# A transformer layer with a table of 16,384 experts: order of the work around the one-hot stage, and u rests moved to GpSimd

## What was changed

Six things are moved. TensorE transposes the gathered tiles' tokens in two turns, with the modulation products between them, into banks 2 and 3 both times; the turn of the modulation rows goes to bank 6 and the last slot transposes to bank 7. ScalarE makes the rounded u of blocks 0 and 1 ahead of the sums of the last head but one, and copies the second tile's tokens later. GpSimd makes the rests of u 0 and 1 before the last head's look-up, and not in the middle of it. VectorE does the weighting, w rest and v rest of block 1 ahead of block 0's row sums, and ScalarE its w and v copies ahead of block 0's coefficients. GpSimd makes the u rests of blocks 4 to 8 too (it made that of block 3 before), each behind a pair of gathers.

```diff
-            for k in range(N_GATHER):
+            def tile_turn(k):
                 t = ORDER[k]
...
-            pe.wait_ge(h2_tok, 2 * N_GATHER)
+            tile_turn(0)
             for g in range(N_ADA3 // ADA_G):
                 ada(S_ADA3 + ADA_G * g, g)
+            pe.wait_ge(h2_tok, 2)
+            tile_turn(1)
             pe.wait_ge(row_copied, GROUPS1 + (N_ADA2 + N_ADA3) // ADA_G)
+            pe.wait_ge(sk_read, SB)
             for g in range(N_ADA3 // ADA_G):
-                last = ada_turn(modrow[2][:, g], 2, g)
+                last = ada_turn(modrow[2][:, g], 6, g)
...
+            token_rows(0)
+            sum_slots(PH - 3, range(2, N_SUMMED))
+            weights_of(PH - 2)
             act.wait_ge(hsplit, 2)
-            u_lead(0, 0, True)
+            act.wait_ge(h2_tp, 2 * N_GATHER)
+            for n in range(2):
+                u_lead(n, n, True)
+            sum_slots(PH - 2, range(N_SUMMED))
             weights_of(PH - 1)
-            u_lead(1, 1, True)
             for g in range(2):
                 copy_rows(S_ADA3 + ADA_G * (g + 1), modrow[2][:, g], g)
+            token_rows(1)
...
-            coefficients(0, 0, True)
             w_lead(1, 1)
             v_lead(1, 1, True)
+            coefficients(0, 0, True)
             coefficients(1, 1, True)
...
+                weigh(1, 1)
                 dot(0, 0, 0, 1)
+                w_rest(1, 1)
+                v_rest(1, 1)
                 v.wait_ge(g_made, ND // 4)
                 for e in range(2):
                     add_row(0, 0, 0, e, fresh=True)
 
             def second_block():
-                weigh(1, 1)
-                v_rest(1, 1)
-                w_rest(1, 1)
...
                     v_rest(n, jj)
-                    if first and jj == 3:
-                        v.wait_ge(ulo_set, 4)
-                    if not (last and jj == JB - 1 or first and jj < 3):
+                    if not (first or last and jj == JB - 1):
                         u_rest(n + 1, (jj + 1) % JB)
...
             expert_step(0, 0, True)
+            v.wait_ge(ulo_set, JB + 1)
...
-            look_up(PH - 1, range(N_GATHER), last_early, last_late, half_last_early, half_last_late, early_rests)
+            early_rests()
+            look_up(PH - 1, range(N_GATHER), last_early, last_late, half_last_early, half_last_late)
...
-            pool.wait_ge(uhi_set, 4)
-            pool.wait_ge(ulo_set, 3)
-            pool.tensor_tensor(ulo[:, 3], uraw[:, 1, 1], uhi[:, 1].bitcast(F32), ALU.subtract).then_inc(ulo_set, 1)
+            def first_rest(n):
+                pool.wait_ge(uhi_set, n + 1)
+                pool.wait_ge(ulo_set, n)
+                pool.tensor_tensor(ulo[:, n % 4], uraw[:, n // 2 % 2, n % 2], uhi[:, n % 2].bitcast(F32), ALU.subtract).then_inc(ulo_set, 1)
+
+            first_rest(3)
             for n in range(2, JB + 1):
                 fetch_pair(n, n, n // 4 + 1, True)
+                if n + 2 <= JB:
+                    first_rest(n + 2)
```

More of the change, by code:

```diff
@@ L144 @@
 FETCH_AT = (2, 3, 4, 5)
+SLOT_BANK = (4, 5, 7)
 def attention_units():
@@ L794, in _ @@
                     for c in range(4):
-                        last = pe.transpose(psum[:, 2 * k + half, c * P:(c + 1) * P], h[:, 4 * half + c, t * P:(t + 1) * P], ident)
+                        last = pe.transpose(psum[:, 2 + half, c * P:(c + 1) * P], h[:, 4 * half + c, t * P:(t + 1) * P], ident)
                     last.then_inc(h2_tp, 1)
-            pe.wait_ge(h2_tok, 2 * N_GATHER)
+            tile_turn(0)
             for g in range(N_ADA3 // ADA_G):
                 ada(S_ADA3 + ADA_G * g, g)
+            pe.wait_ge(h2_tok, 2)
+            tile_turn(1)
             pe.wait_ge(row_copied, GROUPS1 + (N_ADA2 + N_ADA3) // ADA_G)
+            pe.wait_ge(sk_read, SB)
             for g in range(N_ADA3 // ADA_G):
-                last = ada_turn(modrow[2][:, g], 2, g)
+                last = ada_turn(modrow[2][:, g], 6, g)
             last.then_inc(ada_tp, 1)
-            pe.wait_ge(sk_read, SB)
             for k in range(N_DENSE):
@@ L810, in _ @@
                 pe.wait_ge(slot_summed, 1 + N_SUMMED * (PH - 1))
-                pe.transpose(psum[:, 4 + k, 0:P], ef[:, N_GATHER + k, :], ident)
-                pe.transpose(psum[:, 4 + k, P:2 * P], gw[:, N_GATHER + k, :], ident).then_inc(by_slot, 1)
+                pe.transpose(psum[:, SLOT_BANK[k], 0:P], ef[:, N_GATHER + k, :], ident)
+                pe.transpose(psum[:, SLOT_BANK[k], P:2 * P], gw[:, N_GATHER + k, :], ident).then_inc(by_slot, 1)
             pe.wait_ge(mod_set, GROUPS1 + 1 + N_MID)
+            pe.wait_ge(h2_tok, 2 * N_GATHER)
             early = [(n, c, k) for n in range(2) for c in range(DC) for k in range(3)]
@@ L1111, in _, with token_rows @@
                     sum_slots(head, range(2, N_SUMMED))
-            for k in range(N_GATHER):
+            def token_rows(k):
                 for half in range(2):
                     act.wait_ge(h2_tp, 2 * k + half + 1)
[L1115 to L1118, removed]
+                    act.copy(h2tok[:, k, 512 * half:512 * (half + 1)], psum[:, 2 + half, :]).then_inc(h2_tok, 1)
             def u_lead(n, jj, first=False):
@@ L1135, in _ @@
                 act.wait_ge(by_slot, k + 1)
-                act.copy(eT[:, t * P:(t + 1) * P], psum[:, 4 + k, 0:P]).then_inc(slot_number, 1)
-                act.copy(gT[:, t * P:(t + 1) * P], psum[:, 4 + k, P:2 * P])
-                act.activation(gnT[:, t * P:(t + 1) * P], psum[:, 4 + k, P:2 * P], ACT.Copy, scale=-1.0).then_inc(slot_set, 1)
+                act.copy(eT[:, t * P:(t + 1) * P], psum[:, SLOT_BANK[k], 0:P]).then_inc(slot_number, 1)
+                act.copy(gT[:, t * P:(t + 1) * P], psum[:, SLOT_BANK[k], P:2 * P])
+                act.activation(gnT[:, t * P:(t + 1) * P], psum[:, SLOT_BANK[k], P:2 * P], ACT.Copy, scale=-1.0).then_inc(slot_set, 1)
             def distance(b):
@@ L1645, in _ @@
             tried_numbers(2)
-            read_mod(2 + N_MID, 2, N_ADA3, M_G2)
+            read_mod(2 + N_MID, 6, N_ADA3, M_G2)
             dense_numbers(2)
@@ L1821, in _, with look_up @@
             pool.memset(ones[:], 1.0).then_inc(ones_set, 1)
-            def look_up(i, order, hit_early, hit_late, half_early, half_late, first=None):
+            def look_up(i, order, hit_early, hit_late, half_early, half_late):
                 pool.wait_ge(ranked, i + 1)
@@ L1839, in look_up @@
                 pool.wait_ge(number_step, (i + 1) * NUMBER_STEPS)
-                if first is not None:
-                    first()
                 pool.wait_ge(found, 2 * i + 2)
```

## The program it belongs to

```python
m = jax.nn.silu(cond) @ w_ada + b_ada                     # six modulation vectors, the last is gate2
h2 = RMSNorm(x) * (1 + scale2) + shift2
q = (h2 @ w_q).reshape(T, 8, 2, 128)
v1, i1 = top_k(q[:, :, 0] . sub_keys[:, 0], 16); v2, i2 = top_k(q[:, :, 1] . sub_keys[:, 1], 16)
sc, ci = top_k(v1 + v2 (all pairs), 16);  e = i1[ci // 16] * 128 + i2[ci % 16];  g = softmax(sc)
act = einsum('td,tkd->tk', h2, u_tab[e])                  # 16384 x 1024 table
y = einsum('tk,tkd->td', gelu(act) * g, v_tab[e])
x = x + gate2 * y
```

## The kernel as it stood

| | |
|---|---|
| time before, median of 3 | 1745.02 us |
| the profiled execution's own time | 1741.99 us |
| its span | 1740.2 us |
| TensorE (matmul) busy | 1668.0 us (96%) |
| VectorE busy | 1557.3 us (89%) |
| ScalarE busy | 866.6 us (50%) |
| GpSimd busy | 654.0 us (38%) |
| granted TensorE clock, mean | 0.985 |
| DMA, 740 to 1700 us | busy share 1.00, 401 GB/s |
| TensorE busy, 740 to 1700 us | 959.62 of 960 us |
| VectorE busy, 740 to 1700 us | 923.07 of 960 us |

### Its profile

One profiled execution on the slowest core, in us unless ns is written; L12 is line 12 of the kernel. 1 busy time (PEld: TensorE's weight loads), 2 busy tenths in 40 slices (PEclk: granted clock), 3 DMA queues, 4 the chain that ended last, 5 costly groups with the idle time before them and its releaser, 6 DMA issues.

```text
span 1740.2 us, 29908 instructions
## 1 busy us (share of the span) xinstructions
PE 1668.0 (96%) x9344; PEld 1403.3 (81%) x9344; DVE 1557.3 (89%) x3196; ACT 866.6 (50%) x2431; POOL 654.0 (38%) x644
## 2 busy tenths in 40 slices
PE   6999999999966999999999999999999999999997
PEld 4566777866645788999999989999899999999896
DVE  3887863499999999999999999999999999999998
ACT  3222564346787995444444444444444444444443
POOL 0000000034558994444444444443444444443442
PEclk9999999999987999999999999999999999999999
DMA  9343102211134778999999999999999999999996
GB/s 357 120 143 126 74 1 77 72 61 49 61 118 164 223 212 326 402 402 396 405 401 395 410 403 399 402 407 388 407 406 399 400 403 404 402 408 399 397 398 211
DMA packets 129316, 505.91 MB, mean 291 GB/s; under 512 B 9184, under 2 KB 64096, under 8 KB 79968
## 3 DMA queue, kind: packets, MB, share of 16 engines
q0 software_dynamic: 36864, 268.45, 38.2%
q1 hardware_dynamic: 92096, 236.49, 36.7%
q10 hardware_dynamic: 288, 0.13, 0.0%
HBM read 477.18 MB, written 25.10 MB: 289 GB/s over the span
## 4 chain that ended last, share of the span: by engine, by line
DVE 37%; DMA 21%; issue 19%; PE 19%; POOL 1%; ACT 1%; DVEq 1%; POOLq 0%; SPq 0%
DMA slab<-table,ixr 21%; DVE slab L1738 9%; PE psum L500 7%; DVE slab L1688 5%; DVE ulo L1629 5%; PE psum L735 3%; DVE slab L1728 3%; DVE vlo L1715 2%; DVE slab L1692 2%; DVE slab L1723 2%; PE psum L501 2%; PE psum L665 1%; DVE wlo L1711 1%; DVE slab L1543 1%; POOL slab L1870 1%
## 5 line engine op out<-in xcount | busy, mean ns | idle before, releaser
L1870 POOL DMA_INDIRECT slab<-table,ixr x256 | 421.1, 1645 | 603.2 <-DVE slab L1738 551.8
L844 PE MATMUL psum<-hhi,uhi 128*128 128x384 f32 x1008 | 338.9, 336 | 0.4 <-issue 0.2
L844 PE MATMUL psum<-hhi,ulo 128*128 128x384 f32 x1008 | 338.2, 336 | 0.0
L844 PE MATMUL psum<-hlo,uhi 128*128 128x384 f32 x1008 | 337.6, 335 | 0.0
L1738 DVE SCALAR_TENSOR_TENSOR slab<-slab,cf 128x1024 f32<-128x1024 f32 x252 | 323.1, 1282 | 14.8 <-DVE slab L1738 0.5
L1728 DVE SCALAR_TENSOR_TENSOR slab<-slab,h2tok 128x1024 f32<-128x1024 f32 x256 | 311.9, 1219 | 25.7 <-DMA slab<-table,ixr 25.6
L858 PE MATMUL psum<-vhi,whi 128*128 128x512 f32 x762 | 297.6, 391 | 3.1 <-DVE wlo L1711 3.1
L858 PE MATMUL psum<-vhi,wlo 128*128 128x512 f32 x762 | 299.9, 394 | 0.0
L858 PE MATMUL psum<-vlo,whi 128*128 128x512 f32 x762 | 299.7, 393 | 0.0
L500 PE MATMUL psum<-slab 128*128 128x512 f32 x464 | 239.1, 597 | 2.1 <-ACT slab L925 1.7
L1203 ACT CAST whi<-slab 128x384 fp32r<-128x384 f32 x127 | 65.3, 514 | 306.4 <-DVE slab L1723 306.4
(11 more groups left out here) (237 smaller groups left out, 2801.9 us busy)
## 6 DMA issues: line engine op xcount, KB each, us to landing
slab<-ublk SPq DMA_DIRECT2D x64, 1024.0 KB
slab<-vtab SPq DMA_DIRECT2D x63, 1024.0 KB
slab<-wblk SPq DMA_DIRECT2D x90, 512.0 KB, 4.6
g_dram<-slab SPq DMA_DIRECT2D x11, 1984.0 KB, 8.9
slab<-g_dram SPq DMA_DIRECT2D x31, 704.0 KB
slab<-table,ixr POOLq DMA_INDIRECT x256, 9.2
slab<-slab SPq DMA_DIRECT2D x42, 64.0 KB, 1.9
x<-x_in SPq DMA_DIRECT2D x1, 2560.0 KB, 9.6
```

What stands on the lines that cost most here:

```text
L844: last = pe.matmul(psum[:, b, 0:ND], w[:, c, :], m[:, c, :], start=(m_ == 0), stop=(m_ == 3 * DC - 1))
L1870: pool.indirect_dma_start(out=rows[:, sl % GR, :], out_offset=None, in_=table, in_offset=bass.IndirectOffsetOnAxis(ap=ixr[:, half, half_co ...
```

## Forecast, written ahead of the run

The prediction took the first eight expert blocks to become a loop of waits through four engines, with gathers no longer prefetched: 1745 + 40 (five turns) - 3 (waits gone) = 1782 us, range 1766 to 1799.

## On the chip

The edit cost 2.5% of the run time.

The change made the kernel slower: 1786.47 us, the median of 6 runs (1784.58 to 1789.57), against 1744.17 us for the kernel before on the same chip (6 runs, 1743.1 to 1745.47). The ratio is 1.0246, 95% interval 1.0236 to 1.0257, so 42.3 us. That lies in the predicted range of 1766 to 1799, 4.5 us over the predicted time.

A forecast was written before the change was run, and what follows sets the result against it.

The forecast's parts named there:

- The term for the loop: First eight expert blocks: prefetch gone, a turn takes 14 to 19 us, about 16, not 8.1; five turns add 40 us.
- nothing behind would win this back: Blocks after the first eight: they have no slack to win back the 40 us.
- The term for the other moves: First expert blocks and ahead of the one-hot stage: waits go, about 3 us gained; the latter counted 0 to 2 us.
- VectorE's wait of 1.52 us for the v copy and TensorE's wait behind it: In the first expert blocks: both waits go, about 3 us gained.
- 0 to 2 us ahead of the one-hot stage: Modulation turn's 12.13 us wait for ScalarE moves, but new u copies push the last sums back: 0 to 2 us.

## Review

### Why the prediction held, and where a term of it was off

**The main cause.** The kernel is 42.3 us slower because GpSimd, an engine that works in order, was given the u rest (u less its rounded part) of expert block n+2 between the gathers of block n and those of block n+1. That rest waits for ScalarE's rounded u, which ScalarE makes only after the coefficients of block n, so after VectorE's dots on block n's gathered rows. Until then GpSimd issues nothing, and what had been a gather issued a block ahead became a loop: dots, coefficient, copies of v and u, rest, gathers, landing, next dots. The change with nothing undone but these five rests took 1746.57 us instead of 1786.47; the kernel before with nothing added but them took 1784.9 us instead of 1743.76.

**The term for the loop was right in its mechanism and near in size.** The prediction put a turn, from one block's first dot to the next block's, at 14 to 19 us, about 16, where 8.1 stood, for five turns, 40 us together. The five distances between the first dots of blocks 2 to 7 were 21.0, 16.6, 17.3, 16.3 and 18.1 us. The first is outside that range: with the rests back on VectorE it is still 13.4 us, so some 5 us of it belong to the other moves. With the rests alone added to the kernel before, the five turns took 85.7 us against 42.3 us, 17.1 us each and 43.4 us together. In time the rests cost 1786.47 - 1746.57 = 39.9 us. It also held that nothing behind would win this back: from block 8's first dot to the end it is 1010.2 us before and 1009.7 us after.

**How the 39.9 us divide.** With GpSimd only waiting for the u copy, and VectorE making the rests, the kernel took 1777.85 us: 31.3 us are the wait, 8.6 us the work of the rests in the loop. That is less than the 17 us that five rests of 3.4 us add up to; why is not shown. With the same rests on GpSimd one pair of gathers later it took 1751.13 us: the work as such, out of that place, costs 4.6 us. So most of the loss comes from the place of this work in GpSimd's order, and little from its being on GpSimd.

**The term for the other moves was mis-sized, with its sign.** The prediction took off 3 us for VectorE's wait of 1.52 us for the v copy and TensorE's wait behind it, and counted 0 to 2 us ahead of the one-hot stage, which its sum leaves out. The second came: that stage began 1.6 us earlier, and the trace puts it down to GpSimd's rests of u 0 and 1, which no longer run beside VectorE's last search (a cast of 0.18 us had taken 2.36 us beside them, a product of 1.20 us had taken 2.62 us). The first did not: with the rests of blocks 4 to 8 back on VectorE, the kernel with all other moves took 2.8 us more than before (1.0 to 4.5 by the interval), where 3 us less had been counted. This step of the prediction failed: 3 us off against 2.8 us more is 5.8 us, enough for the 4.5 us by which the measured time lies over 1782 us. What the trace shows: VectorE does block 1's weighting and rests (about 2.1 us) ahead of the sums that free block 0's row buffers, so the gathers of block 2 are issued 8.4 us behind the first dot and not 6.2 us; VectorE waits 5.24 us for the second row, and TensorE stands still for 7.0 us where it had waited 3.1 us. The wait moved, and grew. That block 1's work ahead of those sums is what makes it grow is read from the order of these lines; no run put it back by itself. The prediction looked at who waits at that place and not at which buffers the moved work keeps. No run took these moves one by one, so how the 2.8 us divide stays open. The traces can't settle it: up to block 8's first dot this one is 1.1 us longer than that of the kernel before, and the distance from there to the end differs between the traces, at 1010 to 1015 us, by more than 2.8 us.

**TensorE's clock looks like a follower.** Between 685 and 700 us the granted clock was 0.61 in the changed kernel, so for most of that time the lower of its two levels (1.2 GHz), behind an idle time of 7.6 us, and it was 0.80 over the loop from 677 to 763 us. The trace shows no cost of it: in the whole stretch from 655 to 800 us VectorE waited for gathered rows alone.

### What to carry to other kernels

On an engine that issues another engine's transfers, work in program order is a gate for every transfer behind it. Before such work is put between two prefetches, follow what it waits for: if that ends later than the prefetch could have been issued, the prefetch is gone, and in each block the price is what the open loop is longer than the block was (here 17.1 us instead of 8.5 us), even where the work itself is short or nothing: the wait alone cost 31.3 of 39.9 us. Where it must be there, place it behind the transfers of the next block (here 35 of 40 us). And an instruction moved forward can move back the one that frees a buffer (here the gathers came 2.2 us later behind the first dot), so look for who waits for that buffer.

### What the runs showed of the hardware

In these traces elementwise instructions of GpSimd and VectorE on SBUF hold each other up. In the changed kernel GpSimd's rest took 2.36 us where no such instruction of VectorE ran beside it (512.8 us), and 3.41 us where a VectorE rest had begun 0.01 us ahead of it (684.90 against 684.89; that one took its usual 1.22 us), and VectorE's next instruction, a weighting of 0.55 us, took 2.69 us and ended 0.4 us after GpSimd's. A dot product that met such a rest took 3.43 us instead of 1.21 us, a cast 2.36 us instead of 0.18 us. The Trainium skill, page "SBUF — State Buffer", section "SBUF: two separate sides", states that the two engines share a pair of ports under a lock for the whole instruction, that the one that starts first gets it and the other fully blocks, and that VectorE needs the pair in its two-port modes, or with two inputs in SBUF against a GpSimd instruction that reads SBUF. By that, the trace agrees: each VectorE instruction named here has two SBUF inputs or is a cast, and the weighting and the dot product ended 0.4 and 1.1 us behind the end of GpSimd's rest, near their own lengths of 0.55 and 1.21 us.

Gathers of 1 MB landed 7.5 us after issue in the changed kernel (median, 664 to 760 us, DMA share 0.56, 206 GB/s), against 9.8 us in the kernel before (664 to 740 us, DMA share 0.97, 389 GB/s). With about half the traffic the median was a quarter lower, and the loop that waits for these landings still took 16 to 21 us a turn.
